# Moving three 2 MB transfers of a decoder-layer kernel as two halves of four channel blocks

**Profiler page.** How to read it: one execution, slowest core, us unless ns; L and a number is a source line. 1 busy time by engine, 2 the same in 40 slices (tenths; PEclk the granted TensorE clock), 3 DMA queues, 4 the chain that set the end, 5 groups by cost and what they waited for, 6 DMA issues and landing times.

```text
span 2241.4 us, 29940 instructions; the slowest of 8 cores (2222.7 to 2241.4 us)
## 1 busy us (share of the span) xinstructions
PE 1772.2 (79%) x9378; PEld 845.2 (38%) x9548; DVE 1391.0 (62%) x2214; ACT 1097.1 (49%) x1742; POOL 401.7 (18%) x487
## 2 busy tenths in 40 slices
PE   0651616556999999898999899989998989899895
PEld 0350202222444434443444344434443444344342
DVE  7632604467587747785678568856875688454623
ACT  1621604374457535754575457645764576344412
POOL 4110201211221122111311131103110411020100
PEclk9955757778999999999999999999999999999998
DMA  7498897853553566455654655465547553542441
GB/s 139 137 126 165 117 151 171 242 154 113 194 196 138 188 204 212 149 186 174 210 184 168 201 198 171 155 217 194 182 151 225 195 182 135 185 150 76 160 178 57
DMA packets 84201, 377.05 MB, mean 168 GB/s; under 512 B 23120, under 2 KB 23376, under 8 KB 52176
## 3 DMA queue, kind: packets, MB, share of 16 engines
q1 hardware_dynamic: 72928, 335.53, 43.9%
q0 software_dynamic: 11120, 39.60, 12.0%
HBM read 345.67 MB, written 68.16 MB: 185 GB/s over the span
## 4 chain that ended last, share of the span: by engine, by line
PE 58%; DMA 11%; DVE 11%; ACT 7%; issue 6%; POOL 3%; another core or an unknown queue 2%; SPq 2%; DVEq 0%; ACTq 0%; POOLq 0%
PE bank L435 32%; PE bank L655 15%; DMA R<-sc_z 4%; DMA outT<-R 3%; DVE R L873 2%; PE bank L366 2%; DMA bf_mix<-ring 2%; POOL UG L1561 1%; ACT R L1253 1%; DMA UG<-U 1%; PE bank L484 1%; SPq L1665 1%; PE bank L406 1%; PE bank L362 1%
## 5 line engine op out<-in xcount | busy, mean ns | idle before, releaser
L435 PE MATMUL bank<-h2b,ring 128*128 128x512 bf16 x1995 | 457.6, 385 | 40.6 <-ACT rl L1467 30.1
L655 PE MATMUL bank<-ffb,ring 128*128 128x512 bf16 x1995 | 455.5, 382 | 9.1 <-DVE ffb L1126 6.3
L1572 POOL TENSOR_SCALAR R<-R,vecs 128x512 f32<-128x512 f32 x192 | 222.8, 1173 | 996.4 <-ACT h2b L1253 487.4
L435 PEld LDWEIGHTS bank<-h2b,ring 128*128 128x128 bf16 x2048 | 200.6, 99 | 284.7 <-issue 58.1
L655 PEld LDWEIGHTS bank<-ffb,ring 128*128 128x128 bf16 x2048 | 201.2, 99 | 249.9 <-issue 14.7
L1126 DVE TENSOR_TENSOR ffb<-rl 128x512 bf16<-128x512 f32 x256 | 172.5, 692 | 146.0 <-ACT rl L1467 144.6
L435 PE MATMUL bank<-ba,ring 128*128 128x512 bf16 x1000 | 228.4, 382 | 13.1 <-ACT ba L1253 9.0
L1467 ACT ACTIVATE rl<-bank 128x512 f32<-128x512 f32 x256 | 147.9, 595 | 159.7 <-PE bank L435 143.3
L435 PE MATMUL bank<-hb,ring 128*128 128x512 bf16 x752 | 173.2, 384 | 21.5 <-ACT hb L1253 10.3
L1065 DVE SCALAR_TENSOR_TENSOR R<-R,bank 128x512 f32<-128x512 f32 x128 | 85.8, 684 | 154.7 <-POOL R L1572 79.5
L1403 ACT ACTIVATE bb<-R 128x1024 bf16<-128x1024 f32 x64 | 67.4, 1054 | 200.0 <-DVE R L1065 200.0
(11 more groups left out here) (248 smaller groups left out, 2740.2 us busy)
## 6 DMA issues: line engine op xcount, KB each, us to landing
ring<-bf_ff1a SPq DMA_DIRECT2D x32, 1024.0 KB, 6.0
ring<-bf_ff2a SPq DMA_DIRECT2D x32, 1024.0 KB, 6.9
ring<-bf_ff1b SPq DMA_DIRECT2D x32, 1024.0 KB, 5.2
ring<-bf_ff2b SPq DMA_DIRECT2D x32, 1024.0 KB, 6.8
ring<-sc_c SPq DMA_DIRECT2D x28, 896.0 KB, 5.0
ring<-bf_in SPq DMA_DIRECT2D x21, 1024.0 KB, 6.8
xt<-xT SPq DMA_DIRECT2D x8, 2048.0 KB, 9.8
sc_z<-xt SPq DMA_DIRECT2D x8, 2048.0 KB, 11.8
```

The lines of the kernel that those rows point to most:

```text
L435: ins = PE.matmul(b[:], w[:, m % 4, kt, :], rhs(kt), start=kt == 0, stop=kt == 7)
L655: ins = PE.matmul(b[:], w[:, m % 2, kt, :], ffb[:, kt, :], start=kt == 0, stop=kt == 15)
L1572: POOL.tensor_scalar(out=r[:, kt, :], in0=r[:, kt, :], scalar1=vc(gname, kt), scalar2=vc(bname, kt), op0=ALU.mult, op1=ALU.add).then_inc(S ...
```

**Starting point.**

| | us |
|---|---|
| median of 3 runs | 2244.89 |
| lowest of them | 2240.46 |
| the profiled execution | 2242.5 |
| its span on core 2, the slowest (first to last instruction) | 2241.4 |
| spans of the other seven cores | 2222.7 to 2237.9 |

**Reference program.**

```python
h = layer_norm(x, ln_in_g, ln_in_b)
z = h @ w_in[l]
y_s5 = s5_mixer(z[..., :512], ...)                      # complex diagonal scan, GELU, GLU
y_lru = rglru_mixer(z[..., 512:1024], z[..., 1024:])    # causal conv, gates, linear scan
y = jnp.concatenate([rms_norm(y_s5, g_s5[l]), rms_norm(y_lru, g_lru[l])], axis=-1)
h = layer_norm(ALPHA * h + y @ w_mix_out[l], ln1_g[l], ln1_b[l])
ca = memory_cross_attention(h, layer_norm(mem, ...), w_q[l], w_k[l], w_v[l], w_o[l])
h = layer_norm(ALPHA * h + ca, ln2_g[l], ln2_b[l])
ff = jnp.square(jax.nn.relu(h @ w_ff1[l])) @ w_ff2[l]   # 1024 -> 4096 -> 1024
h = layer_norm(ALPHA * h + ff, ln3_g[l], ln3_b[l])
```

**Modification.** The three transfers of 2 MB are cut into two of 1 MB each, channel blocks 0 to 3 and 4 to 7.

- Output store: `sp_out(n, h)`. Half 0 goes in SP's third step of z (letter 5 of `SCHED`) after ACT's first four affines, half 1 in the fifth step of z, where the whole store stood.
- Reload of R: both halves stand where the whole stood, each after its own semaphore (`d_out0` and `d_out1` now count halves, not buffers). POOL waits for half 0 ahead of block 0 and for half 1 ahead of block 4.
- Input load: `sp_input(n, h)`. Half 0 goes five steps of f earlier, after `l_g1`, half 1 where the whole stood, after `r_out`. DVE and ACT wait for each half ahead of the instruction that reads it.
- `ring_pass`, which nothing called, is gone.

```diff
     def dve_f(n):
-        DVE.wait_ge(S["d_xt"], 16 * (n + 1))
+        DVE.wait_ge(S["d_xt0"], 16 * (n + 1))
         if n:
             DVE.wait_ge(S["g_out"], 4 * n)
         DVE.tensor_tensor(out=n_xb[:, 0:2], in0=xt[:, 0:4:2, :], in1=xt[:, 1:4:2, :], op=ALU.add)
         yield
+        DVE.wait_ge(S["d_xt1"], 16 * (n + 1))
...
     def act_f(n):
-        ACT.wait_ge(S["d_xt"], 16 * (n + 1))
...
         for h in range(2):
+            ACT.wait_ge(S[f"d_xt{h}"], 16 * (n + 1))
             ACT.activation(n_sq[:, 4 * h:4 * h + 4, :], xt[:, 4 * h:4 * h + 4, :], AF.Square).then_inc(S["n_sq"], 1)
...
         for kt in range(8):
             if before is not None:
                 POOL.wait_ge(S[before], m0 + kt + 1)
+            elif kt % 4 == 0:
+                POOL.wait_ge(S[f"d_zl{kt // 4}"], 16 * (n + 1))
...
     def pool_x(n):
-        POOL.wait_ge(S[f"d_zl{n % 2}"], 16 * (n // 2 + 1))
...
+    def sp_input(n, h):
+        SP.dma_start(out=xt[:, 4 * h:4 * h + 4, :], in_=xT_v[:, 4 * h:4 * h + 4, n * NT:(n + 1) * NT]).then_inc(S[f"d_xt{h}"], 16)
...
-        for _ in range(42):
+        for _ in range(37):
+            yield
+
+        if n + 1 < NCH:
+            SP.wait_ge(S["l_g1"], 4 * (n + 1))
+            sp_input(n + 1, 0)
+        for _ in range(5):
             yield
         if n + 1 < NCH:
             SP.wait_ge(S["r_out"], 4 * (n + 1))
-            SP.dma_start(out=xt[:], in_=xT_v[:, :, (n + 1) * NT:(n + 2) * NT]).then_inc(S["d_xt"], 16)
+            sp_input(n + 1, 1)
...
-        if n >= 2:
-            SP.wait_ge(S[f"d_out{n % 2}"], 16 * (n // 2))
-        SP.dma_start(out=R[n % 2][:].rearrange("p a b -> p (a b)"), in_=sc_z[n % 2]).then_inc(S[f"d_zl{n % 2}"], 16)
+        for h in range(2):
+            if n >= 2:
+                SP.wait_ge(S[f"d_out{h}"], 16 * (n - 1))
+            SP.dma_start(out=R[n % 2][:, 4 * h:4 * h + 4, :].rearrange("p a b -> p (a b)"),
+                         in_=sc_z[n % 2][:, 2048 * h:2048 * h + 2048]).then_inc(S[f"d_zl{h}"], 16)
...
+    def sp_out(n, h):
+        SP.wait_ge(S["y_aff"], 8 * n + 4 * h + 4)
+        if n == NCH - 1:
+            SP.wait_ge(S[f"d_out{h}"], 16 * n)
+        SP.dma_start(out=outT_v[:, 4 * h:4 * h + 4, n * NT:(n + 1) * NT],
+                     in_=R[n % 2][:, 4 * h:4 * h + 4, :]).then_inc(S[f"d_out{h}"], 16)
+
     def sp_z(n):
-        for _ in range(4):
-            yield
-        SP.wait_ge(S["y_aff"], 8 * (n + 1))
-        SP.dma_start(out=outT_v[:, :, n * NT:(n + 1) * NT], in_=R[n % 2][:]).then_inc(S[f"d_out{n % 2}"], 16)
+        yield
+        yield
+        sp_out(n, 0)
+        yield
+        yield
+        sp_out(n, 1)
         yield
```

More of the change, by code:

```diff
@@ L329, in landing @@
         landed.append((S[which], 16 * loads[which]))
[L331 to L335, removed]
     def ring_take(name, k, sem, value):
@@ L1630, in sp_program @@
         SP.dma_start(out=csl[:], in_=csl_d).then_inc(S["d_csl"], 16)
-        SP.dma_start(out=xt[:], in_=xT_v[:, :, 0:NT]).then_inc(S["d_xt"], 16)
+        sp_input(0, 0)
+        sp_input(0, 1)
         SP.dma_start(out=ident[:], in_=ident_d).then_inc(S["d_ident"], 16)
@@ L1651, in sp_program @@
         periods(sp_f, sp_x, sp_y, sp_z, sp_top_up)
-        SP.wait_ge(S["d_out0"], 16 * (NCH // 2))
-        SP.wait_ge(S["d_out1"], 16 * (NCH // 2))
+        SP.wait_ge(S["d_out0"], 16 * NCH)
+        SP.wait_ge(S["d_out1"], 16 * NCH)
     def sp_setup_lags():
```

**Outcome.** The kernel now needs 1.6% less time.

The changed kernel took 2207.55 us (median of 4 runs, from 2204.21), the kernel before 2243.89 beside it. The ratio is 0.9838, 95% interval 0.9813 to 0.9863: a gain of 36 us, inside the two per cent that count as the same. The forecast was 2216, its range 2198 to 2239. Some runs of most kernels here, of the kernel before too, took 2289 to 2487 us with a slower clock on one die; the ratios leave them out, so kernels are compared by ratio.

A forecast was written before the change was run, and what follows sets the result against it. PE was taken to lead, stalled by the late reload of R. Terms of 17.4 + 4.3 + 2.9 + 1.2 + 1.9 = 27.7 us off 2242.5 gave 2214.8, forecast as 2216 with half the runs' 2.4 excess; range 2198 to 2239.

The forecast's parts named there:

- What bounds the kernel: Whole span: PE leads the chain, but stood idle 33.0 us at L1065, waiting for the reload of R.
- The reload by halves: Periods 3 to 7: half 0 lands 3.3 us earlier by its size; PE gains 17.4 us in all.
- The slow clock: After PE's stall in periods 3, 4 and 7: granted clock 0.65, expected full; gain 3.8 us each, 3.0 in the others.
- Periods 2 and 8: PE's waits for R there, 0.60 + 1.78 and 1.87 us, go: 4.3 us gained together.
- the last store: End of the kernel: 6.9 us behind the last affine shrink to 4.0 for half 1, 2.9 us gained.
- the input load of chunk 1: Prologue: half 1 lands when the whole did, at 342; one sum and one square on half 0 need not wait, 1.9 us.
- L978 in period 1 begins near 342: Sign that the forecast is right: in period 1, L978 starts near 342 us.
- The first input load: Kernel start: DVE's first sum on xt moves ahead of the landing of half 1, 1.2 us gained.
- Rival A: Reload of R: its halves land together, block 0 waits as before, only 6.0 us gained, 2237.7; chance 0.15.
- Rival B: Prologue: 2 KB rows of xt's half 0 fill queue turns beside POOL's casts, 4.2 us lost, 2222; chance 0.12.
- Rival C: PE's waits for R: all 33.0 us go, and the slow clock in three periods, 2196; chance 0.08.
- Rival D: SP stands still at store half 0, delaying weight loads, 2252 at 6; sign: long mid-kernel wait at L1714; chance 0.05.

The follow-up runs named there:

- e6_store_late: The changed kernel with both halves of the output store issued where the whole store stood; ratio 0.9912 to the kernel before.
- e1_reload_halves: The kernel before with only the reload of R in halves, both waiting for the whole store; ratio 0.9914 to the kernel before.
- e7_reload_first: The changed kernel with store half 1 in z's fourth step and, from chunk 2, the reload in the fifth, ahead of the bf_in load; 2197.74 us, ratio 0.9806.
- e5_store_early: The changed kernel with both store halves in SP's third step of z, ahead of three weight loads; ratio 0.9853 to the kernel before.
- e11_store_late_less: Store halves placed where the whole store stood in the changed kernel, three quarters of the output of chunks 0 to 6 unwritten; ratio 0.9847.

**Why the prediction was right, and where it missed.**

- **The sum.** 2207.55 lies in the range, and 36 us in the 18 to 38 of the forecast, but the terms add up to 27.7: a quarter of the gain was not in them.
- **What bounds the kernel.** Right. Nearly all of the gain in the middle lies at `w_mix`, and waits of PE for L1060 fell to 8.3 where "about 10" stood.
- **The reload by halves.** The size term, 3.3 us, measured 3.4 with the reload cut alone, and 16.8 of its 17.4 us came. The step that failed is the one behind it: "I take 3.3, because up to 1039.2 the queue was busy with `bf_in`". It weighed only the earlier issue (which is indeed worth little, 0.3 us in `e6_store_late`) and took the queue's load as given. But the change itself lightens the queue: 1 MB of the store leaves the place just ahead of `bf_in`, and half 0 lands in all 5.0 us earlier, in the upper part of its bounds, 2.8 to 5.9. The term was 17.4 and measured 24.1. The forecast called half 1 of the store "a shorter store" for SP's issue, and did not count its bytes against `bf_in`.
- **By the Trainium skill**, "DMA: Bandwidth & Descriptors", Anatomy of one DMA, half 0 would be 2.4 us earlier by its bytes, an estimate. The section gives its figures for DMAs issued from GpSimd, and SP issues the reload. Cut alone it was 3.4 us earlier, so here the row (3.3) was the better source. The rule of at least 1 MiB a DMA (Bandwidth) was met, and no loss by the cut shows.
- **The slow clock.** Right in period 4, 1.00 against 0.65, and misread in period 5: the forecast has the clock fall in periods 3, 4 and 7, but the window of period 5 before had 0.70, and after it still has 0.79. Period 5 was taken at 3.0 and gained 3.9; the other four gained 4.9 to 5.4, where 3.8 and, in period 6, 3.0 stood.
- **Periods 2 and 8** (5.2 for 4.3), **the last store** (2.6 for 2.9) and **the input load of chunk 1** (2.1 for 1.9) hold. Half 1 landed when the whole did: the sum that waits for it began 50.4 us after its issue, and 51.3 after that of the whole. "L978 in period 1 begins near 342" was a sign that the forecast's own working does not give: L978 (now L972) waits for half 0 alone and began at 328.4, and it is L980 (now L975) that waits for half 1; it began at 337.0. The first input load (1.2) is within what starts scatter by, and open.
- **Rival A** is refuted by `e1_reload_halves`: block 0 came 3.4 us earlier. **Rival B**: from 285 to 330 the hardware queue finished 682 packets beside 306 of the other, not one for one, and 2.35 MB, no less than before. The Trainium skill, "DMA: Bandwidth & Descriptors", Queues, rings and completion order, has an engine change queues only after a whole packet, which may hold up to 64 descriptors; by that rule small rows need not cost turns. The counts do not speak against it, but the trace does not show how many records make up a turn. **Rival C**: the whole stall goes only when the reload passes `bf_in`; that brings 32.6 us in periods 3 to 7. `e7_reload_first` took 2197.74, near the 2196 of C, but by an order of SP's stream that the change does not make. **Rival D** by `e5_store_early`. SP's wait at L1714 is long (91.9 us in all, 43.4 of them ahead of the last store, with nothing behind it), and that sign of D was badly chosen: SP waited there and nobody waited for SP.

**What to carry to other kernels.**

When a load is late, write down all that stands ahead of it in its queue with its bytes, before and after the change. Each of those entries is a term, also those the change moves for another reason. Before cutting a transfer, try its place: here the reload ahead of the next weight load, uncut, removed the stall that halves only shortened.

**What was not expected of the hardware.**

- A store counts against loads behind it after its issue is long past: 9 us after the issue of 2 MB, 2.7 us of packets remained, and with 1.5 MB fewer bytes at the same place the next 2 MB of loads were done 1.1 us earlier (`e6_store_late` to `e11_store_late_less`) and POOL began 1.5 us earlier.
- Cutting 2 MB into two of 1 MB cost no bandwidth: counted from the issue of `bf_in`, the second half landed after 13.0 us (`e1_reload_halves`) and the whole after 13.6 (before), in the mean, with the reload issued at 3.3 in both.
